# A two-block transformer on one core: unscaled pieces for the first six projection blocks of the large mixer

**Profiler page.** The page is one execution under the profiler, slowest core; times in us unless marked ns, Lnnn a source line. Parts: engine busy times, 40 slices in busy tenths (PEclk is TensorE's granted clock), DMA queues, the critical chain, the costliest instruction groups (busy, mean ns, idle before and its releaser), DMA issues.

```text
span 2866.5 us, 60073 instructions
## 1 busy us (share of the span) xinstructions
PE 2717.7 (95%) x21805; PEld 2623.7 (92%) x21812; DVE 1380.7 (48%) x2501; ACT 1493.7 (52%) x2269; POOL 2206.3 (77%) x1681
## 2 busy tenths in 40 slices
PE   8999999999999999999989989999999899898997
PEld 8999988889999989898889989998999899788997
DVE  2125435646556554525556554346433733735335
ACT  4444455555555545455465554457545644555445
POOL 8876766757988967666858968978898699667994
PEclk9999999999999999999999999999999999999998
DMA  6544434434554544433434544544555355444552
GB/s 242 183 169 151 142 124 135 153 118 155 184 175 158 187 143 170 133 133 133 162 118 155 183 147 162 183 147 159 170 184 187 126 189 185 135 135 148 188 183 78
DMA packets 123000, 452.12 MB, mean 158 GB/s; under 512 B 13650, under 2 KB 13650, under 8 KB 122196
## 3 DMA queue, kind: packets, MB, share of 16 engines
q1 hardware_dynamic: 121104, 441.43, 45.8%
q10 hardware_dynamic: 1732, 8.39, 0.8%
HBM read 448.72 MB, written 1.05 MB: 157 GB/s over the span
## 4 chain that ended last, share of the span: by engine, by line
POOL 45%; PE 25%; issue 23%; DVE 5%; ACT 2%; POOLq 0%; DVEq 0%; ACTq 0%
POOL wl L372 23%; POOL wl L373 22%; PE R L407 6%; PE R L411 6%; PE R L410 6%; PE Y L407 1%; PE Y L411 1%; PE Y L410 1%; DVE M L2260 1%; DVE XLB L1904 0%; ACT wh L1140 0%; PE Y L647 0%; PE R L512 0%; DVE G L2259 0%; PE R L570 0%
## 5 line engine op out<-in xcount | busy, mean ns | idle before, releaser
L372 POOL TENSOR_TENSOR wl<-raw,wh 128x512 fp32r<-128x512 f32 x836 | 1112.3, 1331 | 639.1 <-ACT wh L1140 632.9
L407 PE MATMUL R<-XHB,wh 128*128 128x256 f32 (+1 forms) x4264 | 1218.8, 286 | 15.9 <-DVE XLB L2279 6.2
L411 PE MATMUL R<-XHB,wl 128*128 128x256 f32 (+1 forms) x4264 | 1209.5, 284 | 0.0
L410 PE MATMUL R<-XLB,wh 128*128 128x256 f32 (+1 forms) x4264 | 1205.6, 283 | 0.0
L373 POOL TENSOR_TENSOR wl<-raw,wh 128x512 fp32r<-128x512 f32 x836 | 1144.4, 1369 | 0.0
L1140 ACT ACTIVATE wh<-raw 128x1024 fp32r<-128x1024 f32 x836 | 877.3, 1058 | 298.8 <-PE R L407 218.8
L407 PEld LDWEIGHTS R<-XHB,wh 128*128 128x128 f32 x4264 | 810.9, 190 | 23.7 <-POOL wl L373 10.4
L410 PEld LDWEIGHTS R<-XLB,wh 128*128 128x128 f32 x4264 | 814.1, 191 | 1.8 <-issue 1.0
L411 PEld LDWEIGHTS R<-XHB,wl 128*128 128x128 f32 x4264 | 812.5, 191 | 0.0
L407 PE MATMUL Y<-BH,wh 128*128 128x256 f32 x1408 | 398.0, 283 | 1.3 <-DVE BL L1828 1.3
L411 PE MATMUL Y<-BH,wl 128*128 128x256 f32 x1408 | 396.4, 282 | 0.0
(11 more groups left out here) (402 smaller groups left out, 3187.9 us busy)
## 6 DMA issues: line engine op xcount, KB each, us to landing
raw<-in_stream SPq DMA_DIRECT2D x836, 512.0 KB, 3.3
G<-in_wcmp ACTq DMA_DIRECT2D x2, 2048.0 KB, 7.8
G<-in_mem ACTq DMA_DIRECT2D x2, 1024.0 KB, 7.2
TB<-in_table SPq DMA_DIRECT2D x1, 1312.0 KB, 12.4
X<-in_x SPq DMA_DIRECT2D x2, 512.0 KB, 5.1
out_dram<-X ACTq DMA_DIRECT2D x4, 256.0 KB, 2.2
WS<-in_mix_w ACTq DMA_DIRECT2D x2, 256.0 KB
G<-in_p ACTq DMA_DIRECT2D x2, 256.0 KB, 3.3
```

The costliest lines, as they stand in the source:

```text
L372: pool.tensor_tensor(wl[:, s, 0:512], raw[:, r, 0:512], wh[:, s, 0:512].bitcast(F32), ALU.subtract)
L407: i = pe.matmul(o, wh[w], hi, start=start, stop=False, skip_group_check=True)
L410: pe.matmul(o, wh[w], lo, start=False, stop=False, skip_group_check=True)
L411: i = pe.matmul(o, wl[w], hi, start=False, stop=stop, skip_group_check=True)
```

**Timings so far.**

| | before |
|---|---|
| median of 3 runs | 2869.8 us |
| the profiled execution's own time | 2868.27 us |
| its span | 2866.5 us |
| granted TensorE clock, mean over the span | 0.975 |
| busy share PE / PEld / GpSimd / ScalarE / VectorE | 95% / 92% / 77% / 52% / 48% |
| PE, 128x256 matmul of a dense block | 283 to 286 ns each, overlapping its neighbours |
| GpSimd, the two halves of a remainder (L372, L373) | 1331 and 1369 ns each |
| ScalarE, rounding of a block (L1140) | 1058 ns |

**Reference program.**

```python
def _layer_norm(x, g, b):
    mu = jnp.mean(x, -1, keepdims=True)
    var = jnp.mean(jnp.square(x - mu), -1, keepdims=True)
    return (x - mu) * lax.rsqrt(var + LN_EPS) * g + b

def first_block(x, mem, ...):
    for l in range(DEPTH):
        x = _layer_norm(a * x + 0.5 * _swiglu(x, ...), ln1_g[l], ln1_b[l])
        mix = _token_mixing(x, w_in[l], b_in[l], ...)       # the large mixer
        x = _layer_norm(a * x + mix, ln2_g[l], ln2_b[l])
        x = _layer_norm(a * x + _cross_attention(x, mem, ...), ln3_g[l], ln3_b[l])
        x = _layer_norm(a * x + 0.5 * _swiglu(x, ...), ln4_g[l], ln4_b[l])
    return x

def _token_mixing(h, w_in, b_in, ...):
    z = h @ w_in + b_in                                     # 34 chunks of 128 columns, then 32 of gates
    (u, v, cb, cc, ch, q_lat, kv_lat, k_rope, ...) = jnp.split(z, offs, axis=-1)
    ...                                                     # four branches, each gated by a sigmoid of a part of z
    return merged @ w_o

def second_block(x, p, ...):
    for layer in range(DEPTH):
        x = x + 0.5 * swiglu(rmsnorm(x, ffn_norm[layer, 0]), ...)
        ...
    return rmsnorm(x, final_norm)
```

**Change tried.** At the large mixer's entry (both layers) the norm before it is replaced by the entry on unscaled pieces: centring, piece of the rounded part, remainder and squares alternate, and TensorE starts on the first piece. The first three projection blocks run together on those pieces, then the sum of squares, then three more blocks, all 258 columns wide. VectorE scales their six chunks by the root and collects the bias column, ScalarE adds it. Meanwhile X gets its gain, scale and bias in place, and while the sixth block runs, each piece that it has read is replaced by the normal one. Then three blocks run together on the normal pieces, and the others follow as before; TensorE's small side products of the chunks 3 to 8 stand behind the ninth block, and ScalarE's parts of them are moved accordingly. At the entry of the second block, behind the last layer norm of the first, VectorE's scaling of X and the making of the remainders alternate piece by piece, where all eight scalings came before all remainders, and two activation table loads of ScalarE are left out.

```diff
@@ -253,7 +253,7 @@
         LB = sb("LB", [P, 3, DC])
         LC = sb("LC", [P, 5, 4])
         BB = sb("BB", [P, 2, 2])
-        BQ = sb("BQ", [P, 4])
+        BQ = sb("BQ", [P, 8])
 
         Y = ctx.enter_context(nc.psum_tensor("Y", [P, 4, 512], F32))
         R = ctx.enter_context(nc.psum_tensor("R", [P, RING, 512], F32))
@@ -265,6 +265,7 @@
         small_landed, x_landed, wcmp_landed = sem("small_landed"), [sem("x_landed0"), sem("x_landed1")], sem("wcmp_landed")
         x_scaled, x_final, head_ready, head_hi, head_split, head_taken = (sem("x_scaled"), sem("x_final"), sem("head_ready"),
                                                                            sem("head_hi"), sem("head_split"), sem("head_taken"))
+        piece_read = sem("piece_read")
         x_squared, sq_added, sum_ready = sem("x_squared"), sem("sq_added"), sem("sum_ready")
         lb_shifted, lb_exp, stored_ready = sem("lb_shifted"), sem("lb_exp"), sem("stored_ready")
         mix_landed, in_landed = sem("mix_landed"), sem("in_landed")
@@ -311,7 +312,7 @@
         WC = G[:, :, :, :].rearrange("p a c t -> p a (c t)")
         HH, HL = BH, BL
         HEADS = [Y[:, b, 0:T] for b in (3, 0, 3, 1)]
-        SQ = Y[:, 3, T:2 * T]
+        SQ, RS = Y[:, 3, T:2 * T], Y[:, 3, 0:T]
         EB = M
         HID = W8
         flat = lambda v: v.rearrange("p a t -> p (a t)")
@@ -412,7 +413,7 @@
                 if end is not None:
                     i.then_inc(end, 1)
 
-            def dense(hi, lo, k_tiles=DC, ready=None, width=T):
+            def dense(hi, lo, k_tiles=DC, ready=None, width=T, passed=None):
 
                 s = weights()
                 for j in range(8 // k_tiles):
@@ -422,7 +423,7 @@
                             ready(k)
                         a = (j * k_tiles + k) * P
                         three(o[:, 0:width], (slice(None), s, slice(a, a + P)), hi[:, k, :], lo[:, k, :], k == 0,
-                              k == k_tiles - 1, begins=j == 0 and k == 0, end=chunk_ready if k == k_tiles - 1 else None)
+                              k == k_tiles - 1, begins=j == 0 and k == 0, end=chunk_ready if k == k_tiles - 1 else passed)
 
             def together(n, hi, lo, ready, width=T, lead=0):
 
@@ -578,6 +579,17 @@
                 stats((n, lambda c: W8[:, c, :]), lambda c: from_act())
                 if scaling is not None:
                     scaling()
+
+            def unscaled_six(hi, lo, width):
+
+                together(3, hi, lo, split_ready, width)
+                need(sq_added, 3)
+                for c in range(2):
+                    i = pe.matmul(SQ, ONES, W8[:, c, :], start=c == 0, stop=c == 1, skip_group_check=True)
+                i.then_inc(sum_ready, 1)
+                for _ in range(2):
+                    dense(hi, lo, width=width)
+                dense(hi, lo, width=width, passed=piece_read)
 
             def scores(u, a):
                 S = Y[:, u % 2, :]
@@ -815,8 +827,11 @@
                     if c == 32:
                         token_mix()
 
+                unscaled_six(XHB, XLB, T + 2)
                 together(3, XH, XL, split_ready)
-                for c in range(3, Z_N):
+                for c in range(3, 9):
+                    aside(c)
+                for c in range(9, Z_N):
                     dense(XH, XL)
                     aside(c)
 
@@ -1090,7 +1105,7 @@
             pe.wait_ge(small_landed, 48)
             from_act()
             for l in range(DEPTH):
-                norm(DC, xs, True, lambda c: from_dve())
+                means(lambda c: from_dve())
                 first = mixer(l)
                 from_dve()
                 dense(BH, BL)
@@ -1199,9 +1214,10 @@
                 if c % 2 == 1:
                     act.activation(flat(W8[:, c - 1:c + 1, :]), flat(X[:, c - 1:c + 1, :]), ACT.Square).then_inc(x_squared, 1)
 
-            def pieces(gain, bias=None):
-
-                act.preload_act_table_set("natural_log_exp_and_others")
+            def pieces(gain, bias=None, table=True):
+
+                if table:
+                    act.preload_act_table_set("natural_log_exp_and_others")
                 if bias is not None:
                     give_dve(act.activation(XHB[:, :, T:T + 2], bias.unsqueeze(2).to_broadcast([P, DC, 2]), ACT.Copy))
                 for c in range(DC):
@@ -1217,12 +1233,23 @@
                         piece(p, gain)
                 skip(DC)
 
-            def late_root(eps):
+            def late_root(eps, keep=False):
 
                 need(sum_ready)
                 step(act.activation(S2[:, 0:T], SQ, ACT.Ln, scale=1.0 / D, bias=EPS[:, eps:eps + 1]))
                 give_dve(act.activation(S3[:, 0:T], S2[:, 0:T], ACT.Exp, scale=-0.5))
-                act.preload_act_table_set("exp_and_others")
+                if not keep:
+                    act.preload_act_table_set("exp_and_others")
+
+            def piece_again(c, src):
+
+                act.wait_ge(piece_read, t.up(piece_read))
+                give_dve(act.activation(XH[:, c, :], src, ACT.Copy))
+
+            def last_again(src):
+
+                act.wait_ge(chunk_ready, t.value("chunk"))
+                give_dve(act.activation(XH[:, DC - 1, :], src, ACT.Copy))
 
             def ffn(kind, late=None, eps=None):
                 def gate(j):
@@ -1419,9 +1446,45 @@
                         took(act.activation(S4[:, 0:T], o[:, 0:T], ACT.Copy), "cmp_t")
                         act.preload_act_table_set("exp_and_others")
 
-                for c in range(Z_N):
+                def biased(c):
+                    from_dve()
+                    return act.activation(Z[:, c, :], Z[:, c, :], ACT.Identity, bias=BQ[:, c:c + 1])
+
+                def shifted(c):
+                    need(x_scaled)
+                    return act.activation(X[:, c, :], X[:, c, :], ACT.Identity, bias=col(f"ln1_b{l}", c))
+
+                late_root(0, keep=True)
+                skip(6)
+                split_next()
+                split_next()
+                biased(0)
+                biased(1)
+                step(biased(2))
+                split_next()
+                for c in range(4):
+                    i = shifted(c)
+                step(i)
+                aside(2)
+                for c in range(4, DC):
+                    i = shifted(c)
+                step(i)
+                split_next()
+                biased(3)
+                biased(4)
+                split_next()
+                for c in range(DC - 1):
+                    piece_again(c, X[:, c, :])
+                biased(5)
+                last_again(X[:, DC - 1, :])
+                split_next()
+                for c in range(6, Z_N):
                     z(c)
-                    aside(c)
+                    if c == 8:
+                        aside(5)
+                        aside(7)
+                    if c > 8:
+                        aside(c)
 
                 def gate(b, c):
                     split_next()
@@ -1725,8 +1788,8 @@
             ffn("first", constants)
             t.up(y_ready, 4)
             for l in range(DEPTH):
-                norm(DC, xs, True, 1.0 / D, 0, lambda c: col(f"ln1_b{l}", c), XH, keep=True)
-
+                pieces(lambda c: col(f"ln1_g{l}", c), col(f"ln1_b{l}", 0, DC))
+                skip(1)
                 act.dma_start(WC[:, :, :], wcmp[l]).then_inc(wcmp_landed, 16)
                 act.dma_start(WS[:, :, :], mix_w[l]).then_inc(mix_landed, 16)
                 act.dma_start(BSR, mix_b[l]).then_inc(mix_landed, 16)
@@ -1742,10 +1805,10 @@
                     ffn("ln", eps=0)
                     t.up(y_ready, 4)
                 else:
-                    norm(DC, xs, True, 1.0 / D, 0, None, None)
+                    norm(DC, xs, True, 1.0 / D, 0, None, None, keep=True)
             for l in range(DEPTH):
                 rms = lambda: norm(DC, xs, False, 1.0 / D, 1, None, XH)
-                pieces(lambda c: col(f"ffn_g{l}_0", c))
+                pieces(lambda c: col(f"ffn_g{l}_0", c), table=l > 0)
                 ffn("rms", eps=1)
                 t.up(y_ready, 4)
                 rms()
@@ -1910,10 +1973,15 @@
             def late_root(eps):
 
                 from_act()
-                y, u = S3[:, 0:T], Y[:, 3, 0:T]
+                y, u = S3[:, 0:T], RS
                 step(stt(u, SQ, D * eps, y, ALU.add, ALU.mult))
                 step(stt(u, u, -0.5 / D, y, ALU.mult, ALU.mult))
                 step(stt(y, u, 1.5, y, ALU.add, ALU.mult))
+
+            def low_again(c, src):
+
+                from_act()
+                give_pe(tt_(XL[:, c, :], src, XH[:, c, :].bitcast(F32), ALU.subtract))
 
             def entry_ln(gain, bias):
 
@@ -2000,7 +2068,7 @@
                 step(stt(u, u, -0.5 * scale, y, ALU.mult, ALU.mult))
                 take(stt(y, u, 1.5, y, ALU.add, ALU.mult), m)
 
-            def norm(n, src, mean, scale, eps, gain, bias, hi, lo, between=0, behind=0):
```

(39 more changed lines are left out.)

**Outcome.** Change in run time: +0.76%.

The changed kernel takes 2892.0 us (median of 4 runs, 2887.78 to 2892.43) against 2869.9 us before (median of 4 runs, one more than in the table ahead): 1.0076 times the time before, 95% interval 1.0063 to 1.0088. The profiled execution took 2892.01 us, its span is 2890.2 us, 23.7 us longer than before, at a mean granted clock of 0.971 (0.975 before).

A forecast was written before the change was run, and what follows sets the result against it. TensorE, busy 95% of the span, was taken to bound the kernel, so only its gaps at three entries count. About +4 us per layer, twice +8, and -1.5 at the RMS entry gave +6.5: 2876.0 us, range 2863.0 to 2887.0.

The forecast's parts named there:

- The direction: Whole kernel: forecast about 6.5 us slower; chances slower 0.51, same 0.30, faster 0.19.
- the main mechanism: Large mixer's entry, weight path: fourth and ninth weight blocks are rounded later, so TensorE waits, +3 and +6 us per layer.
- the first block would start 8.2 us earlier: Large mixer's entry: TensorE starts the first block near 208.3 us instead of 216.5, taking off 8.2 us per layer.
- the fourth block would come late: Large mixer's entry: ScalarE rounds this block behind the root, about 4.8 us of TensorE idle instead of 1.8, +3.
- The wait in front of the joint group with the ninth block: Second joint group at the mixer's entry: bias, copy, rounding and remainder at least 5.2 us, about 6 with piece copies.
- the queue of copies: Piece copies ahead of the ninth block's rounding: lengthen its chain from at least 5.2 to about 6 us.
- The clock: Behind two new gaps at the mixer's entry: matmuls every 0.213 instead of 0.118 us again, partly, +3 us per layer.
- The extra sums: Large mixer's entry: added sums cost about 0.5 us per layer.
- At the RMS entry: Second block's entry: alternating starts TensorE over 5 us earlier, but the last remainder comes no earlier, -1.5 us.

**Why the time rose, and rose more than three times as far as forecast.**

The forecast was 2876.0 us, between 2863 and 2887; measured were 2892.0 us. The direction held, and so did the main mechanism, weight blocks that come late; the size of one of its waits did not.

The main cause: at the large mixer's entry the change lets TensorE start 8 us earlier, but puts ScalarE's rounding of the fourth and of the ninth weight block behind work that depends on TensorE's own results. ScalarE's rounding feeds GpSimd's remainder, which feeds TensorE, so TensorE stands for 4.7 us in front of the fourth block and for 10.4 us in front of the joint group of the seventh to ninth, in each of the two layers. With the six roundings moved to where their buffers come free, and all arithmetic of the change kept, the kernel took 2868.7 us (2866.4 to 2877.1) instead of 2892.0, against 2870.2 us for the kernel before beside it.

Point by point:

- That the first block would start 8.2 us earlier was right. From the first centring to the first matmul it took 9.8 us before and 1.8 us after.
- That the fourth block would come late, with 4.8 us of waiting because it is rounded behind the root, was right: 4.67 us in the first layer, the same in the second, against 1.8 and 1.5 us before.
- The wait in front of the joint group with the ninth block was forecast at about 6 us, from bias, copy, rounding and remainder (5.2 us) and a short queue of copies. It was 10.4 us, and this is the step that failed. The chain named ScalarE's operations and left out what ScalarE waited for: the bias of the sixth chunk waits for VectorE's scaling, and in VectorE's sequence seven remainders of normal pieces, 5.01 us, stand ahead of it. With VectorE's scaling moved ahead of them the wait fell to 7.4 us; with the ninth block's rounding moved ahead of the copies instead, it was 5.3 us and the time 2881.9 us. The term was short by 4.4 us per layer, 8.8 us in all: 3.0 of the 4.4 us by VectorE's order. The other 1.4 us fit the queue of copies, which was put at 0.8 us: the seven copies end at 237.3, 2.3 us behind the sixth block's last matmul.
- The clock was put at +3 us per layer. Behind both long waits matmuls came every 0.213 us, at a granted clock of 0.50, until 228.7 and 249.3 us in the first layer, and every 0.12 us afterwards. That is 4.8 and 4.0 us at the lower of the two levels, 1.2 GHz, which cost an estimated 3.9 us together (some 41 matmuls, each 0.095 us further apart). A loss of this kind before, 2.4 us by the same estimate for some 25 matmuls, went away, as the first joint group ran at a granted clock of 1.00, 2.4 GHz. So the net was about +1.5 us; this term was too high.
- The extra sums were put at 0.5 us. The sum of the squares, now between the third and the fourth block, is 1.0 us of TensorE's work (four products).
- Not in the sum: TensorE waits 1.3 us more per layer for squares of a later chunk. ScalarE makes them later; that its own wait for the scaled latents holds it up is read from its order, and no run tests it.
- Together the start (-8.0), the two waits (+2.9 and +10.4), the clock (+1.5), the sums (+1.0) and the squares (+1.3) make +9.1 us in the first layer, where the stretch grew by 9.8.
- At the RMS entry, the entry of the second block, 1.5 us of gain were forecast, with the reason that the last remainder would come no earlier. Counted from the first centring it came 1.9 us earlier, and the entry gained 2.3 us; with the feed-forward behind it the gain was 0.9 to 2.3 us in the five kernels that have this edit. So this number came near by luck, as its reason failed: VectorE's list of operations is the same, but not their lengths. Before, GpSimd's remainder of the fourth block fell into it, and beside it an addition took 1.65 us instead of 0.69, and two remainders of pieces 1.91 us instead of 0.96; after, ScalarE rounds that block only behind the pieces.

From the feed-forward's output to the compression the traces differ by +19.0 us for the two mixer entries together (61.9 us each before, 71.7 and 71.1 us after) and by -2.3 us at the RMS entry, which makes +16.7 us. The medians differ by 22.1 us, and the spans of the two profiled executions by 23.7. The other 5 to 7 us lie outside these three entries, and they do not come with the change in a steady way. In the same count, the span less the three entries within one profiled execution against the same before, 13.1 us lie outside with only VectorE's scaling of the sixth chunk moved, 6.9 us with all six roundings early, 1.9 us with only the second block's entry changed, and -0.3 us with only the ninth block rounded early. A part of it goes with the clock: two stretches of the second block with nearly the same work ran at a granted clock of 0.97 and 0.95 before, 0.95 and 0.93 after, which over 100 us makes an estimated 2 us each, and the stretches from one adding up to the next in which they lie, 305.0 and 238.1 us before, took 1.7 and 2.0 us longer. With the mixer's entries left as before and only the second block's entry changed they differ by -0.5 and +1.8 us, so the second of them does not come from the mixer. The two stretches:

```profile
1900.00:2000.00 100.00, 88.09 (x671) 81.48 (x669) 63.09 (x92) 69.73 (x112) 76.47 (x54) 0.97 0.43 143
2200.00:2300.00 100.00, 89.42 (x690) 86.60 (x691) 62.61 (x89) 60.02 (x93) 74.22 (x56) 0.95 0.43 143
```

```profile
1919.20:2019.20 100.00, 89.89 (x671) 83.31 (x669) 60.42 (x90) 69.46 (x112) 74.98 (x54) 0.95 0.43 143
2219.20:2319.20 100.00, 89.49 (x676) 86.63 (x675) 61.63 (x88) 57.90 (x92) 72.22 (x54) 0.93 0.43 140
```

The columns are the stretch, its length, busy time of TensorE, its weight loads, VectorE, ScalarE and GpSimd, the granted clock, the DMA share and GB/s; the first fence is before, the second after. What moves the clock there stays open.

**What to carry to other kernels.**

An earlier start can turn into a loss if the operands' supply is not moved up with it; here moving it up took the loss away, without a gain over the kernel before. In an engine's fixed sequence, put the work that feeds another engine where its buffer comes free, ahead of work that waits for results. To size a wait, follow the chain through each engine's own order, not only through the data: here a 0.4 us scaling stood behind 5 us of remainders that nobody needed yet. A joint group that asks for all its weight blocks before its first product waits for the last of them.

**What the runs showed of the hardware.**

An addition of VectorE on 128x512 elements took 1.65 us while GpSimd ran a remainder, and 0.69 us with GpSimd idle. At the entry of the second block, before and then after:

```profile
1720.47 1.28 POOL L372 TENSOR_TENSOR wl<-raw,wh 128x512 fp32r<-128x512 f32 x1 [18.65 <-ACT wh L1140]
1720.65 1.65 DVE L1908 TENSOR_TENSOR W<-W 128x512 f32<-128x512 f32 x1
1721.71 1.73 POOL L373 TENSOR_TENSOR wl<-raw,wh 128x512 fp32r<-128x512 f32 x1
```

```profile
1740.34 0.69 DVE L1971 TENSOR_TENSOR W<-W 128x512 f32<-128x512 f32 x1
1745.66 1.33 POOL L373 TENSOR_TENSOR wl<-raw,wh 128x512 fp32r<-128x512 f32 x1 [22.30 <-ACT wh L1155]
```

GpSimd's half beside it took 1.73 us instead of 1.28. VectorE's seven remainders of normal pieces at the mixer's entry show the same: after the change the last four took 0.45 us each with GpSimd idle, and all seven 0.72 us on average, 5.01 us together; with the ninth block rounded early, so that its remainder ran beside them, the seven took 6.02 us. The Trainium skill, "SBUF — State Buffer", section "Who interferes with whom", says that a VectorE instruction with two SBUF inputs contends with a GpSimd instruction that reads SBUF. These rows agree: both operations read two tensors from SBUF.

A wait of TensorE of 1.9 us ahead of the first joint group, the same in all four kernels with the unscaled pieces, had two outcomes in the first layer. In the changed kernel and with the ninth block rounded early matmuls came every 0.12 us behind it, and the granted clock from 206 to 220 us was 1.00. With VectorE's scaling of the sixth chunk moved, and with all six roundings early, they came every 0.21 us until 213.6 and 213.4 us, and the granted clock over the same stretch was 0.88; the root came 1.1 to 1.2 us later, counted from the adding up of the feed-forward's output. All four kernels have the same instructions up to this group. What decides between the two outcomes stays open.
